# Leaving out the passes over a tile of ones ahead of two TensorE stages

### What is the reference?

```python
h = rmsnorm(x, ln_pre_mix)
p = h @ w_in                      # split into GLA heads, retention heads, gates
y_gla = (head_layernorm(gla_mixer(...)) * silu(g_r)) @ w_gla_out
y_ret = (head_layernorm(retention_mixer(...)) * silu(r_g)) @ w_ret_out
merged = sigmoid(a_gla) * y_gla + sigmoid(a_ret) * y_ret
x = x + rmsnorm(merged @ w_mix_out, ln_post_mix)
h = rmsnorm(x, ln_pre_ffn)
u = causal_dwconv(h @ w_ffn_up, conv_w, conv_b)
u_val, u_gate = split(u, 2)
x = x + rmsnorm((gelu(u_gate) * u_val) @ w_ffn_down, ln_post_ffn)
```

### What was edited?

```diff
         def tensor_program(pe):
             pe.wait_ge(sem["ones_set"], 1)
-            pe_warm(0, 16)
             for kind, i in SCHEDULE:
...
                     name, value = pair_out(at - 3)
                     pe.wait_ge(sem[name], value)
                     if i == 0:
-                        pe_warm(7, 5)
                         name, value = pair_out(at - 2)
                         pe.wait_ge(sem[name], value)
                         pe_beside(pe, n, (bank, bank + 1, pair_of(kind, 2)[1]), g_in, "g_done",
```

### What does the profiler show before the change?

The page is one execution under the profiler, slowest core; times in us unless marked ns, Lnnn a source line. Parts: engine busy times, 40 slices in busy tenths (PEclk is TensorE's granted clock), DMA queues, the critical chain, the costliest instruction groups (busy, mean ns, idle before and its releaser), DMA issues.

```text
span 591.9 us, 9974 instructions; the slowest of 8 cores (589.9 to 591.9 us)
## 1 busy us (share of the span) xinstructions
PE 582.6 (98%) x4139; PEld 548.1 (93%) x4139; DVE 289.8 (49%) x539; ACT 181.2 (31%) x314; POOL 51.6 (9%) x80
## 2 busy tenths in 40 slices
PE   9999999999999999999999999999999999999996
PEld 7788999989988888899999999999999999999984
DVE  4888969683914334346200100446701284336785
ACT  6943433333110001025113611211100233225583
POOL 0000000000220303000000000111300002222310
PEclk9999999999999999999999999999999999999999
DMA  8973837456892524237871210789999879999940
GB/s 229 329 221 109 237 112 194 125 152 174 219 301 93 186 72 153 72 104 236 264 253 37 69 38 1 238 257 288 295 286 293 291 250 301 298 291 293 290 145 37
DMA packets 35613, 115.89 MB, mean 196 GB/s; under 512 B 4368, under 2 KB 8080, under 8 KB 35440
## 3 DMA queue, kind: packets, MB, share of 16 engines
q1 hardware_dynamic: 31072, 106.80, 58.8%
q10 hardware_dynamic: 4320, 7.93, 4.2%
q0 software_dynamic: 176, 0.52, 0.5%
HBM read 112.05 MB, written 3.19 MB: 195 GB/s over the span
## 4 chain that ended last, share of the span: by engine, by line
PE 91%; DMA 4%; DVE 2%; ACT 1%; issue 1%; SPq 0%; DVEq 0%; ACTq 0%
PE psum L677 42%; PE psum L510 13%; PE psum L512 13%; PE psum L511 13%; DMA gate_scratch<-stage 3%; PE psum L778 2%; PE psum L689 2%; PE psum L768 1%; DMA xt<-in_xt_in 1%; PE psum L745 1%; PE psum L621 1%; PE psum L622 1%; PE psum L817 1%; PE psum L664 0%; PE psum L635 0%
## 5 line engine op out<-in xcount | busy, mean ns | idle before, releaser
L510 PE MATMUL psum<-act_in,w_hi 128*128 128x512 f32 (+2 forms) x384 | 138.1, 360 | 0.3 <-DVE act_in L1203 0.3
L512 PE MATMUL psum<-act_in,w_lo 128*128 128x512 f32 (+2 forms) x384 | 136.6, 356 | 0.0
L511 PE MATMUL psum<-act_in,w_hi 128*128 128x512 f32 (+2 forms) x384 | 136.4, 355 | 0.0
L677 PE MATMUL psum<-hq,w_raw 128*128 128x130 f32 x768 | 91.1, 275 | 0.6 <-ACT q_raw L1008 0.4
L677 PEld LDWEIGHTS psum<-hq,w_raw 128*128 128x128 f32 x768 | 88.7, 190 | 1.6 <-issue 0.9
L510 PEld LDWEIGHTS psum<-act_in,w_hi 128*128 128x128 f32 x384 | 72.2, 188 | 8.4 <-DVE act_in L1203 0.8
L512 PEld LDWEIGHTS psum<-act_in,w_lo 128*128 128x128 f32 x384 | 72.1, 188 | 7.8
L511 PEld LDWEIGHTS psum<-act_in,w_hi 128*128 128x128 f32 x384 | 72.4, 188 | 7.2
L561 DVE TENSOR_TENSOR w_lo<-w_raw,w_hi 128x1024 fp32r<-128x1024 f32 x21 | 25.8, 1230 | 43.9 <-ACT w_hi L557 43.8
L677 PE MATMUL psum<-h,w_raw 128*128 128x130 f32 x320 | 36.3, 274 | 0.0
L677 PEld LDWEIGHTS psum<-h,w_raw 128*128 128x128 f32 x320 | 36.0, 190 | 0.0
(11 more groups left out here) (247 smaller groups left out, 890.9 us busy)
## 6 DMA issues: line engine op xcount, KB each, us to landing
w_raw<-in_w_stream SPq DMA_DIRECT2D x122, 512.0 KB, 5.8
w_x<-in_w_stream SPq DMA_DIRECT2D x28, 512.0 KB, 6.1
w_ret<-in_w_stream SPq DMA_DIRECT2D x27, 512.0 KB, 5.7
w_tail<-in_w_stream SPq DMA_DIRECT2D x7, 512.0 KB, 5.7
gate_scratch<-stage ACTq DMA_DIRECT2D x20, 130.0 KB, 5.6
gate<-gate_scratch ACTq DMA_DIRECT2D x1, 2600.0 KB, 15.7
xt<-in_xt_in SPq DMA_DIRECT2D x5, 512.0 KB, 9.7
w_raw<-in_x_slabs SPq DMA_DIRECT2D x5, 512.0 KB, 5.6
```

The costliest lines, as they stand in the source:

```text
L510: nc.tensor.matmul(o, s_hi, m_hi, start=start, stop=False)
L511: nc.tensor.matmul(o, s_hi, m_lo, start=False, stop=False)
L512: return nc.tensor.matmul(o, s_lo, m_hi, start=False, stop=stop)
L677: last = nc.tensor.matmul(cols(bank, 0, Q), kblock(raw_of(n), k), moving[:, k0 + k, :], start=start and k == 0, stop=stop and k == KT - 1)
```

### What were the times without the change?

| | before |
|---|---|
| measured, median of 3 | 592.88 us |
| the profiled execution's own time | 593.74 us |
| its span on the slowest core (core 7) | 591.9 us |
| spans of the 8 cores | 589.9 to 591.9 us |
| PE busy | 582.6 us (98%) |
| VectorE busy | 289.8 us (49%) |
| ScalarE busy | 181.2 us (31%) |
| first `UP` matmul starts, core 7 | 475.03 us |
| mean granted TensorE clock, 8 cores | 0.997 to 0.999 |

### What did the forecast say?

TensorE, busy 98% of the span, was taken to bound the kernel: 592.88 us, plus 1.15 to 2.3 us of half pace at the head, less up to half regained, gave 594.2 us, range 593.0 to 595.6 us.

### What happened to the run time?

Change in run time: +0.28%.

The kernel takes 594.47 us (median of 19 runs, 593.2 to 596.22) against 592.86 us before: a ratio of 1.0028, 95% interval 1.0022 to 1.0034. That is 1.6 us, 0.28%, slower. The profiled execution took 593.84 us, its span on the slowest core 592.0 us. A few runs took much longer, as one of the 19 before did (666.45 us), and where the cores of such a run are on record some of them had a lowered granted clock; the medians are over all runs, the ratios leave these out. On one of the chips that the experiments ran on, the same kernel took 611.7 us; a part of the experiments is about that difference.

The account below looks back on a forecast made before the run.

Parts of the forecast that it names:

- The pace: First slab at the head: without the dummy matmuls its own matmuls start at half pace, twice their 0.23 us each.
- the loss of each core: Head of TensorE's program: half pace costs core 7 1.15 us and core 3 2.3 us.
- one time of rise: Head: the clock rises 4.7 us after the first slab starts, at 11.0 us on core 7, about 12 us on core 3.
- the step that TensorE hardly waits once the first tiles are in: After the head: TensorE, busy 98% of the span, has no later idle time to win back its loss.
- the forecast's sum: Whole kernel: 592.88 us, plus 1.15 to 2.3 us lost at the head, less up to half regained: 594.2 us.
- the forecast's 1.3 us: Whole kernel: the predicted slowdown, from 592.88 us to 594.2 us; slower by over 0.2% had chance 0.55.
- the 0.8 us of an earlier start: Core 7's head: first slab could start at 6.19 instead of 7.00 us, not gained, since later data comes only at 8.71 us.
- The strongest way to the other side: Head: fast level soon after the first slab starts, 0.8 us earlier start counts, kernel takes 592.2 us; no separate chance given.
- That the first `UP` matmul would start when it did before: Ahead of UP: the dummy matmuls only fill a wait for data, so removing them leaves UP's start unchanged.
- the 1.1 us of the forecast: Ahead of UP: the time TensorE would idle without the dummy matmuls there.
- That the clock would stay: At UP: the idle time of 1.1 us ahead of it would not change the clock.

### Why was the prediction right, and where its steps were off?

The forecast of 594.2 us, slower, was right: 594.47 us was measured. The main cause is the one that it named. TensorE begins at half pace; the products at the head, whose result nothing reads, used to bring it to full pace in time in which hardly any data was there, and without them the first slab's own matmuls do it. With only the head's products left out the kernel took 594.55 us against 592.82 us, the whole loss; with only those ahead of `UP` left out (the first slab behind the mixer's output) it took, on a chip whose clock doesn't step down, 592.80 us against 592.74 us.

**The pace.** The forecast said that the first slab would take twice its 0.23 us from matmul to matmul, and the trace shows it: 0.43 us from start to start, 13 matmuls long on core 3 (to 12.6 us) and 7 on core 0 (to 9.2 us). The granted clock reads 1.0 in these microseconds, before and after, so the level (1.2 and then 2.4 GHz) has to be read from the pace. With eight products at the head in place of 16, the granted clock of core 4 shows it directly: 0.52 from 8.4 to 11.8 us, where the matmuls are 0.43 us apart, and 1.00 ahead of that, where they are 0.23 us apart. The Trainium skill ("TensorE: Matmul & The Clock Gate", Part 1) states that the array starts at 1.2 GHz, that activity releases it, and that the number of slow matmuls varies from run to run; in the trace it varies from core to core, from 7 to 13 in one execution.

**The size.** The step of the sum that was mis-sized is the loss of each core. The forecast took one time of rise, 4.7 us after the first slab's start, and had a loss of 1.15 us for core 7 and 2.3 us for core 3. With the change the pace rose 3.1 us after the start on core 0, 4.3 us on core 7 and 6.8 us on core 3. Core 7 was 0.55 us late (the same matmul started at 10.97 us, before at 10.42 us). Core 3 was 2.02 us late, although its data came earlier and it started 1.73 us sooner; with only the head's products left out it started with its data at 7.58 us, as before, and was 2.8 us late at the first `UP` matmul (475.90 us against 473.06 us). Core 0 was 1.07 us late at 12.17 us (11.10 us before), yet its span ended only 0.2 us longer than before (590.6 against 590.4 us). Before, that core had waited twice for the first slab's data, as its timeline before shows:

```profile
12.02 0.50 PE L510 MATMUL psum<-act_in,w_hi 128*128 128x512 f32 x1 [0.54 <-DVE act_in L1203]
...
16.24 0.50 PE L510 MATMUL psum<-act_in,w_hi 128*128 128x512 f32 x1 [0.48 <-DVE act_in L1203]
```

After the change it has neither wait, and behind the second of them it is 0.37 us ahead of before (16.66 against 17.03 us). So the step that TensorE hardly waits once the first tiles are in, and that therefore nothing is won back, holds on core 3, where the 2.02 us still stood at `UP` (its data ended at 474.99 us against 472.96 us), and not on core 0, where the two places gave back 1.4 us. What set the time is that the metric takes the slowest of eight cores, with which the forecast's sum did not reckon. Over 20 runs before and 7 after on one chip, the average core went from 590.25 to 591.45 us, 1.2 us, and the slowest core of a run, on average, from 590.96 to 592.71 us, 1.75 us; the median time rose by 2.0 us on that chip and by 1.6 us in the result. So the mechanism was right, and that the forecast's 1.3 us came within 0.3 us of the 1.6 us is in part luck: core 7, the slowest of the profile before, ended 1.0 us sooner with the change, because two waits further on (1.1 us near 177 us and 0.4 us near 155 us) were not there again.

**The earlier start.** That the 0.8 us of an earlier start would not be gained was right: core 7 started 0.78 us earlier (6.22 against 7.00 us) and was 0.55 us late at 10.97 us all the same. The strongest way to the other side, a fast level soon after the start, didn't come: the earliest rise of the eight cores is at 9.2 us.

**UP.** That the first `UP` matmul would start when it did before missed by 0.15 us: it followed its data by 0.25 us in place of 0.10 us. The idle time ahead of it was 1.32 us, not the 1.1 us of the forecast; in the trace before, core 7's products began 1.24 us ahead of the end of the data's write. That the clock would stay held in the 19 runs of the result and on one chip of the experiments, and fails on another: there, leaving out UP's products alone gave 610.8 us, and the whole change 611.7 us, since about 4 us after the idle time the granted clock of pairs of cores stepped to 0.81 until the end. The forecast gave that no room in its range, and on that chip it would have missed by 17 us. That leaving out the products brings the step on that chip is shown by the kernels with and without them (592.8 us against 610.8 us, all else the same). That the idle time is what does it, and not another effect of the products, is likely but not shown, and why the step comes on one chip alone stays open.

### What carries over to other kernels?

Dummy matmuls ahead of the first data spare the first real ones their slow pace, and cost little there: on core 7 the first slab started 0.81 us after its first data was written (7.00 against 6.19 us), and the kernel with them was the faster one all the same. Look at the pace from start to start of the first real matmuls, not at the granted clock alone, and let the dummy ones last until the first data is there (eight in place of 16, which ended 3.3 us too early on one core, gave 594.65 us, as slow as none). On several cores, price a start-up cost that varies by the slowest core, not by the average one. Where dummy work fills an idle time just ahead of a dense stage, time its removal on more than one chip: here it was worth nothing on one and 18 us on another.

### What did the runs show that was not expected?

- A step of the granted clock to 0.81, 4 us after a dense stage had begun, on one chip in all 12 runs of the kernel without UP's products, which idles for 1.3 us ahead of it (610.77 us; two of the runs were profiled, and in the others pairs of cores took 608 to 610 us at a mean clock of 0.958 to 0.960), and on another chip in none of 10 runs of the same instructions (592.80 us).
- The step takes cores in pairs: in an execution of the changed kernel, cores 4 and 5 ran at a mean clock of 0.959 and took 608.8 and 609.5 us, while cores 6 and 7 of the same die took 592.1 and 591.3 us. The Trainium skill ("TensorE: Matmul & The Clock Gate", Part 1) states that a peak-current limit takes a whole die to 13/16 of the clock; 13/16 is the 0.81 of the trace, but the measurement has two cores of the die and not four.
- TensorE's first `UP` matmul starts 0.25 us after its data when TensorE has idled for 1.32 us, and 0.34 to 0.36 us on cores where it has idled for 1.41 us, against 0.10 us when products run right up to it. With two of the five products it is 0.10 us as well, after 0.72 us of idle time.
